# Latent attention in a two-block network: three latent products and an attention of slots over three probability tiles

### What is the reference?

```python
# columns of h @ w_in: cq 192, ckv 128, krope 32, ...
def mla_mixer(cq, ckv, krope, cos, sin, q_a_g, w_uq, kv_a_g, w_ukv, q_g, k_g):
    q = (rms_norm(cq, q_a_g) @ w_uq).reshape(B, S, 4, 96)
    kv = (rms_norm(ckv, kv_a_g) @ w_ukv).reshape(B, S, 4, 64 + 64)
    k_nope, v = jnp.split(kv, [64], axis=-1)
    k = jnp.concatenate([k_nope, krope for every head], axis=-1)
    q, k = rms_norm(q, q_g), rms_norm(k, k_g)          # then rope on the last 32 of each
    return causal_attention(q, k, v)                    # softmax(q k / sqrt(96)) v, keys up to the query
```

### What does the change do?

The 352 columns are laid out anew in memory (query 192, rotated key 32, latent of keys and values 128), so that three products of 128, 96 and 128 columns take the place of four of 128, 64, 128 and 32. ScalarE copies and squares each product after it has landed, makes the tables of the rotation between the first and the second, and TensorE sums the query's squares ahead of the last square. In the attention the probabilities alternate over three tiles, and every engine works in slots: TensorE does the scores of tile t+1, the values of t-2 and the transposes of t-1; ScalarE the copy of t-2 and the exponent of t; VectorE the scaling of t and the normalising of t-1.

```diff
--- before.py
+++ after.py
@@ -1592,7 +1592,7 @@
 def plan_mixer(k, l):
     w_in = k.ins["w_in_2"][l]
     k.want(f"small{l}", k.ins["small"][l], 1, SMALL_COLS)
-    k.want(f"mla{l}", w_in[:, 0:352], DC, 352)
+    k.want(f"mla{l}", k.ins["mla_in"][l], DC, 352)
     k.want(f"pool{l}", w_in[:, 352:608], DC, 256)
     k.want(f"conv{l}", w_in[:, 1632:2144], DC, 512)
     k.want(f"hgrn{l}", w_in[:, 608:1120], DC, 512)
@@ -1680,7 +1680,7 @@
 
 
         with k.stage(7) as (block, landed, product_ready, act_done, dve_done, sums_ready, dve_step, act_step):
-            AP_ = Phases(act_done, ["latents", "squares", "devs", "tables"])
+            AP_ = Phases(act_done, ["tables", "query_squares", "squares", "devs"])
             VP = Phases(dve_done, ["turns", "normed"])
 
             @block.sync
@@ -1692,40 +1692,41 @@
             def _(pe):
                 k.loaded(pe, n0)
                 w = k.chunk(n0)
-                for out, lo, size in ((k.ps[:, 0, :], 0, 128), (k.ps[0:64, 1, :], 128, 64), (k.ps[:, 2, :], 192, 128),
-                                      (k.ps[64:96, 3, :], 320, 32)):
+                for out, lo, size in ((k.ps[:, 0, :], 0, 128), (k.ps[0:96, 1, :], 128, 96), (k.ps[:, 2, :], 224, 128)):
                     for c in range(DC):
                         last = pe.matmul(out, w[:, c, lo:lo + size], k.A[:, c, :], start=(c == 0), stop=(c == DC - 1))
                     last.then_inc(product_ready, 1)
+                AP_.wait(pe, 0, "query_squares")
+                pe.matmul(k.ps[:, 4, :], k.ones[:, :], k.C[:, 0, :], start=True, stop=False)
+                pe.matmul(k.ps[:, 4, :], k.ones[0:64, :], k.C[0:64, 1, :], start=False, stop=True).then_inc(sums_ready, 1)
                 AP_.wait(pe, 0, "squares")
-                pe.matmul(k.ps[:, 4, :], k.ones[:, :], k.C[:, 0, :], start=True, stop=False)
-                pe.matmul(k.ps[:, 4, :], k.ones[0:64, :], k.C[0:64, 1, :], start=False, stop=True)
                 pe.matmul(k.ps[:, 5, :], k.ones[:, :], k.C[:, 2, :], start=True, stop=True).then_inc(sums_ready, 1)
 
             @block.scalar
             def _(act):
-                act.wait_ge(product_ready, 3)
+                act.preload_act_table_set(SILU)
+                act.wait_ge(product_ready, 1)
                 act.activation(cq[0], k.ps[:, 0, :], ACT.Copy)
-                act.activation(cq[1], k.ps[0:64, 1, :], ACT.Copy)
-                act.activation(ckv, k.ps[:, 2, :], ACT.Copy)
-                act.wait_ge(product_ready, 4)
-                for h in range(MLA_H):
-                    ins = act.activation(key[h][64:96, :], k.ps[64:96, 3, :], ACT.Copy)
-                AP_.last(ins, "latents")
                 act.activation(k.C[:, 0, :], k.ps[:, 0, :], ACT.Square)
-                act.activation(k.C[0:64, 1, :], k.ps[0:64, 1, :], ACT.Square)
-                AP_.last(act.activation(k.C[:, 2, :], k.ps[:, 2, :], ACT.Square), "squares")
-                act.wait_ge(sums_ready, 1)
-                act.activation(k.C[:, 3, :], k.ps[:, 4, :], ACT.Ln, bias=col(k, "eps", 0), scale=1.0 / 192).then_inc(act_step, 1)
-                act.activation(k.C[:, 4, :], k.ps[:, 5, :], ACT.Ln, bias=col(k, "eps", 0), scale=1.0 / 128).then_inc(act_step, 1)
-                act.wait_ge(act_step, 2)
-                act.activation(k.C[:, 3, :], k.C[:, 3, :], ACT.Exp, scale=-0.5)
-                AP_.last(act.activation(k.C[:, 4, :], k.C[:, 4, :], ACT.Exp, scale=-0.5), "devs")
-                act.preload_act_table_set(SILU)
                 VP.wait(act, 0, "turns")
                 act.activation(rope[:, 1, :], k.C[0:QK, 5, :], ACT.Sin, scale=TURN)
                 AP_.last(act.activation(rope[:, 0, :], k.C[0:QK, 6, :], ACT.Sin, scale=-TURN,
                                         bias=col(k, "half_pi", 0, QK)), "tables")
+                act.preload_act_table_set(LOG_EXP)
+                act.wait_ge(product_ready, 2)
+                AP_.last(act.activation(k.C[0:64, 1, :], k.ps[0:64, 1, :], ACT.Square), "query_squares")
+                act.activation(cq[1], k.ps[0:64, 1, :], ACT.Copy)
+                for h in range(MLA_H):
+                    act.activation(key[h][64:96, :], k.ps[64:96, 1, :], ACT.Copy)
+                act.wait_ge(product_ready, 3)
+                AP_.last(act.activation(k.C[:, 2, :], k.ps[:, 2, :], ACT.Square), "squares")
+                act.activation(ckv, k.ps[:, 2, :], ACT.Copy)
+                for n, size in enumerate((192, 128)):
+                    act.wait_ge(sums_ready, n + 1)
+                    act.activation(k.C[:, 3 + n, :], k.ps[:, 4 + n, :], ACT.Ln, bias=col(k, "eps", 0), scale=1.0 / size).then_inc(act_step, 1)
+                act.wait_ge(act_step, 2)
+                act.activation(k.C[:, 3, :], k.C[:, 3, :], ACT.Exp, scale=-0.5)
+                AP_.last(act.activation(k.C[:, 4, :], k.C[:, 4, :], ACT.Exp, scale=-0.5), "devs")
 
             @block.vector
             def _(dve):
@@ -1799,7 +1800,6 @@
 
             @block.scalar
             def _(act):
-                act.preload_act_table_set(LOG_EXP)
                 def take(i):
                     t, h, x = of(i)
                     act.wait_ge(product_ready, i + 1)
@@ -1850,8 +1850,11 @@
 
 
     with ExitStack() as own:
-        mx = own.enter_context(k.nc.sbuf_tensor(f"softmax_stats{l}", [P, 2, 4], F32))
+        mx = own.enter_context(k.nc.sbuf_tensor(f"softmax_stats{l}", [P, 3, 4], F32))
         todo = [(h, qt) for h in range(MLA_H) for qt in range(TC)]
+        count = len(todo)
+        prob = [k.tmp[:, 0, :], k.tmp[:, 1, :], k.C[:, 2, :]]
+        keys = lambda i: P * (todo[i][1] + 1)
         with k.stage(9) as (block, scores_ready, scaled, probs_ready, probs_scaled, turned, turned_copied, out_ready, dve_step, copied):
             @block.sync
             def _(sp):
@@ -1866,6 +1869,14 @@
                     pe.matmul(k.ps[:, i % 2, 0:P * (qt + 1)], q[h][0:QK, qt * P:(qt + 1) * P], key[h][0:QK, 0:P * (qt + 1)],
                               start=True, stop=True).then_inc(scores_ready, 1)
 
+                def turn(i):
+                    pe.wait_ge(probs_scaled, i + 1)
+                    if i >= 2:
+                        pe.wait_ge(turned_copied, i - 1)
+                    for j in range(todo[i][1] + 1):
+                        ins = pe.transpose(k.ps[:, 2 + i % 2, j * P:(j + 1) * P], prob[i % 3][:, j * P:(j + 1) * P], k.ident[:, :])
+                    ins.then_inc(turned, 1)
+
                 def weigh(i):
 
                     h, qt = todo[i]
@@ -1877,35 +1888,33 @@
                     ins.then_inc(out_ready, 1)
 
                 scores(0)
-                for i, (h, qt) in enumerate(todo):
-                    if i + 1 < len(todo):
-                        scores(i + 1)
-                    pe.wait_ge(probs_scaled, i + 1)
-                    if i >= 2:
-                        pe.wait_ge(turned_copied, i - 1)
-                    for j in range(qt + 1):
-                        ins = pe.transpose(k.ps[:, 2 + i % 2, j * P:(j + 1) * P], k.tmp[:, i % 2, j * P:(j + 1) * P], k.ident[:, :])
-                    ins.then_inc(turned, 1)
-                    if i:
-                        weigh(i - 1)
-                weigh(len(todo) - 1)
+                for t in range(count + 2):
+                    if t + 1 < count:
+                        scores(t + 1)
+                    if t >= 2:
+                        weigh(t - 2)
+                    if 1 <= t <= count:
+                        turn(t - 1)
 
             @block.scalar
             def _(act):
+                def exps(i):
+                    act.wait_ge(scaled, i + 1)
+                    s = prob[i % 3][:, 0:keys(i)]
+                    act.activation(s, s, ACT.Exp, bias=mx[:, i % 3, 0:1], accum_out=mx[:, i % 3, 1:2]).then_inc(probs_ready, 1)
+
                 def copy_turned(i):
                     act.wait_ge(turned, i + 1)
                     if i >= 2:
                         act.wait_ge(out_ready, i - 1)
-                    n = P * (todo[i][1] + 1)
-                    act.activation(k.tmp[:, 2 + i % 2, 0:n], k.ps[:, 2 + i % 2, 0:n], ACT.Copy).then_inc(turned_copied, 1)
-                for i, (h, qt) in enumerate(todo):
-                    act.wait_ge(scaled, i + 1)
-                    s = k.tmp[:, i % 2, 0:P * (qt + 1)]
-                    act.activation(s, s, ACT.Exp, bias=mx[:, i % 2, 0:1], accum_out=mx[:, i % 2, 1:2]).then_inc(probs_ready, 1)
-                    if i:
-                        copy_turned(i - 1)
-                copy_turned(len(todo) - 1)
-                act.wait_ge(out_ready, len(todo))
+                    act.activation(k.tmp[:, 2 + i % 2, 0:keys(i)], k.ps[:, 2 + i % 2, 0:keys(i)], ACT.Copy).then_inc(turned_copied, 1)
+
+                for t in range(count + 2):
+                    if t >= 2:
+                        copy_turned(t - 2)
+                    if t < count:
+                        exps(t)
+                act.wait_ge(out_ready, count)
                 for j in range(2):
```

(38 more changed lines are left out.)

### What did one profiled run look like?

The page is one execution under the profiler, slowest core; times in us unless marked ns, Lnnn a source line. Parts: engine busy times, 40 slices in busy tenths (PEclk is TensorE's granted clock), DMA queues, the critical chain, the costliest instruction groups (busy, mean ns, idle before and its releaser), DMA issues. The chain is left out here.

```text
span 4385.1 us, 49555 instructions
## 1 busy us (share of the span) xinstructions
PE 3617.0 (82%) x20416; PEld 1903.8 (43%) x20416; DVE 1369.8 (31%) x2292; ACT 727.9 (17%) x1285; POOL 81.2 (2%) x68
## 2 busy tenths in 40 slices
PE   8998569979788888999768487999967666699996
PEld 3433344434377733444234345545432343454553
DVE  1113541121166514561235812101123285311111
ACT  0002321010233301000420211111113121111110
POOL 0000000000011100000000000000000000000000
PEclk9999779989989999999869588999987786799998
DMA  4221112131311034660102024999960110199996
GB/s 150 77 91 48 38 59 72 39 103 58 123 40 45 18 110 172 249 241 30 53 1 77 39 78 201 428 429 429 429 258 0 58 58 4 75 404 430 429 429 284
DMA packets 130036, 696.67 MB, mean 159 GB/s; under 512 B 13072, under 2 KB 18704, under 8 KB 99664
## 3 DMA queue, kind: packets, MB, share of 16 engines
q1 hardware_dynamic: 110176, 650.13, 36.9%
q10 hardware_dynamic: 17392, 35.85, 2.2%
q0 software_dynamic: 2304, 8.39, 0.5%
HBM read 652.91 MB, written 41.42 MB: 158 GB/s over the span
## 5 line engine op out<-in xcount | busy, mean ns | idle before, releaser
L190 PE MATMUL banks<-work_a,weight_ring 128*128 128x512 f32 x1280 | 565.7, 603 | 60.9 <-PEq L140 37.1
L190 PE MATMUL banks<-residual,weight_ring 128*128 128x512 f32 x1280 | 563.0, 602 | 44.6 <-PEq L140 44.6
L2589 PE MATMUL banks<-weight_ring,work_c 128*64 128x512 f32 x2240 | 493.5, 593 | 25.1 <-DMA weight_ring<-in_w 23.3
L190 PEld LDWEIGHTS banks<-work_a,weight_ring 128*128 128x128 f32 x1280 | 247.2, 194 | 378.9 <-issue 355.2
L190 PEld LDWEIGHTS banks<-residual,weight_ring 128*128 128x128 f32 x1280 | 246.0, 193 | 356.8 <-issue 356.8
L190 PE MATMUL banks<-work_b,weight_ring 128*128 128x512 f32 x768 | 334.3, 592 | 4.9 <-DVE work_b L412 3.0
L2589 PEld LDWEIGHTS banks<-weight_ring,work_c 128*64 128x64 f32 x2240 | 176.6, 137 | 334.1 <-issue 287.0
L2578 PE MATMUL banks<-tmp,work_b 128*128 128x128 f32 x2368 | 277.1, 278 | 34.4 <-DVEq L2671 34.4
L2578 PEld LDWEIGHTS banks<-tmp,work_b 128*128 128x128 f32 x2368 | 270.0, 194 | 63.1 <-DVEq L2671 34.7
L2604 PE MATMUL banks<-weight_ring,tmp 128*64 128x512 f32 x1120 | 248.0, 594 | 29.0 <-ACT tmp L2636 29.0
L2679 DVE TENSOR_TENSOR tmp<-tmp,banks 128x512 f32<-128x512 f32 x35 | 37.9, 1082 | 725.0 <-PE banks L2589 725.0
(11 more groups left out here) (532 smaller groups left out, 3779.0 us busy)
## 6 DMA issues: line engine op xcount, KB each, us to landing
weight_ring<-in_w SPq DMA_DIRECT2D x210, 2048.0 KB, 17.6
weight_ring<-in_conv_w_in SPq DMA_DIRECT2D x16, 2048.0 KB, 12.8
work_b<-in_w_ada_chunks SPq DMA_DIRECT2D x12, 2048.0 KB, 7.6
work_c<-in_w_ada_chunks SPq DMA_DIRECT2D x12, 2048.0 KB, 7.5
expert_rows<-work_c ACTq DMA_DIRECT2D x35, 512.0 KB, 10.2
weight_ring<-in_ple_gate SPq DMA_DIRECT2D x8, 2048.0 KB, 9.9
weight_ring<-in_rwkv_w_rkvz SPq DMA_DIRECT2D x8, 2048.0 KB, 8.8
rwkv_scratch<-tmp ACTq DMA_DIRECT2D x48, 256.0 KB, 2.0
```

Of the source, the lines that this page charges most:

```text
L190: last = pe.matmul(bank, w[:, c, m:m + size], src[:, c, :], start=(c == 0), stop=(c == kc - 1))
L2589: ins = pe.matmul(k.ps[side[h], 2 + j, :], xb[:, c, side[h]], slots[j][h][:, c, :], start=(c == 0), stop=(c == DC - 1))
```

### How long did it take before?

| | us |
|---|---|
| median of three runs | 4387.7 (4382.03 to 4391.13) |
| the profiled execution | 4386.89 |
| its span in the trace | 4385.1 |
| PE busy | 3617.0 (82%) |
| DVE busy | 1369.8 (31%) |
| ACT busy | 727.9 (17%) |
| latents, first layer | 2130.9 to 2175.1 |
| attention, first layer | 2214.1 to 2294.7 |

### What happened to the run time?

The kernel now needs 2.4% less time.

The changed kernel takes 4281.1 us (median of four runs, 4273.55 to 4286.51) against 4386.97 us for the kernel before in the same comparison: ratio 0.9758, 95% interval 0.9739 to 0.9777, 106 us less. The profiled execution took 4278.93 us.

What follows compares the result with a forecast made beforehand. The chain through PE, ScalarE and VectorE was taken to set the time. Savings of 13 us in latents and 40 us in attention, in two layers, sum to 106 us: 4387.7 to 4282 us, range 4256 to 4312 us.

Steps and rivals of the forecast that it cites:

- Nothing else waits there, so what the stages save reaches the end: Latents, heads and attention: no large transfers run beside them, so the savings, 2 x (13 + 40) = 106 us, should reach the end.
- Latents, 13 us a layer: Latents stage of each layer, 44.2 us before: fewer products, hidden copies and squares, and a shorter tail save 13 us.
- The products: Latents on PE: the fourth product goes, 16 of 64 instructions in 30.26 us, saving some 7 us.
- the copies and squares: Latents: copies between last product and sums, and two of three squares, move under the products, saving some 3 us.
- the query's sum beside the last square: Latents: the query's sum runs while the last square is taken, saving 1 to 2 us.
- the table load and the sines leaving the tail: End of the latents: the table load (1.28 us) and the sines move out of the tail, saving 1 to 2 us.
- Attention, 40 us left, VectorE with its gaps about 30: Attention of each layer, 80.6 us before: steps overlap, the busiest engine sets the pace, VectorE needs about 30, 40 us expected.
- The clock as a mixture, about 40: Attention on PE: dense work takes 43 to 50 us at low clock, 25 to 30 at full; a mixture gives 40.
- its branch at the lower level: Attention if PE's clock stays at its lower level: some 52 us a layer, total time about 4306 us.
- The strongest way to the other side: Attention copies hold up the next exponent, tiles still cost 5 us, and re-laid weights land late: about 4390 us.

### Why was the prediction right, and which of its terms were not?

**Main cause.** The change took 106 us off because the attention of each layer went from 79.5 and 82.0 us to 38.4 and 38.6. In the kernel before TensorE issued the scores of a tile behind the transposes and the values of earlier ones, and VectorE, which needs the scores for its next step, waited for them 97.3 us over the 32 tiles; afterwards it waited 9.1 us. TensorE's scores now run two tiles ahead of its transposes in place of one, and a third probability tile keeps VectorE from waiting for the transposes instead. The order of the instructions on ScalarE and VectorE is the same in both kernels. With the new latents and the old attention the kernel took 4363.7 us, so the attention gave 83 of the 106 us. With three tiles but the old order it took 4357.1 us: the tile alone gives nothing measurable. With the new order but two tiles, 4302.8 us: the order alone gives 61 us, and the tile 22 more once the order is there. Where the values stand counts only while the scores are one tile ahead: in the old order with two tiles, moving the values ahead of the transposes took the kernel to 4324.3 us, 39 us less; with the scores two tiles ahead, moving them back behind the transposes left the time as it was (4279.3 us, each attention under 4 us longer). Part of these gains is TensorE's clock, which rose with the order (below).

**Nothing else waits there, so what the stages save reaches the end: right.** The stages saved 27.2 + 84.5 = 111.7 us, and the span went from 4385.1 to 4277.1, 108.0; the rest is the scatter of the unchanged stretches. The prediction had 26 + 80 = 106. That the whole came out within 1 us of the time is partly luck: both parts were a little too small, two terms of the latents were off in opposite directions, and unchanged stretches vary by several us.

**Latents, 13 us a layer: right in size (13.8 and 13.4), wrong in one of its terms.** The first layer's 44.46 us, from the first product to the next stage's first, fall into four parts. The products went from 30.26 to 22.92 us, 7.3, said to be 7. The idle time between the last product and the first sum, 3.7 us, went. The sums over partitions took 2170.06 - 2164.88 = 5.2 us and now 2150.73 - 2147.56 = 3.2. For these two parts together, 5.7 us, the prediction had 4 to 5: some 3 for the copies and squares, 1 to 2 for the query's sum beside the last square. What it did not have is the clock. Both kernels run the same three pairs of instructions back to back; before, behind the idle 3.7 us, two of the pairs ran at a granted 0.50 and took 2.07 us each, and right behind the products, at 1.00, a pair takes 1.02 to 1.12 us. That is the 2.0 us which the sums lost. From there to the next stage it was 5.3 us and is 4.7, and about 0.6 of it comes from the query's logarithm, which no longer stands between the last sum and the logarithm of the other latent. Here the prediction put 1 to 2 us down to the table load and the sines leaving the tail, and this is the term that failed: they were worth at most 0.2. Before, the second sine ended at 2175.06 us, and VectorE's last normalising, which the next stage waits for too, at 2174.85. The load of 1.28 us ran beside VectorE's work and set nothing. (The Trainium skill, ScalarE: Activation LUTs, What ACT_TABLE_LOAD costs, gives about 1283 ns for such a load, and the trace agrees, 1.28 us.)

**Attention, 40 us left, VectorE with its gaps about 30: right.** Four tiles take 7.9 us in the steady part, 31 us for sixteen. The stage is 0.8 us for the first scores, 32.3 us in which VectorE is at work (2195.02 to 2227.27 us), and 5.4 us of copies, transposes and values of the last tiles, which nothing overlaps: 38.4 us. (The 54.20 us that the prediction took for TensorE's busy time came from a window which ran on into the next stage; in the attention itself it was 50.59.)

**The clock as a mixture, about 40: right; its branch at the lower level was not reached.** The granted clock went from 0.55 to 0.81 over the stage. The prediction said that if it stayed low the attention would keep 52 us, as TensorE would then set the pace. No run held the clock low under the new order for a whole stage, so that price stays untested, but the traces of the changed kernel point its way. The first layer's first 13 us (0.50 for ten of them), four tiles in the middle at 1.00, and the second layer's first 13 us, all at 0.50:

```profile
2194.20:2207.40 13.20, 13.00 (x45) 7.17 (x46) 9.08 (x24) 5.12 (x16) 0.00 (x0) 0.62 0.01 2
2211.20:2219.00 7.80, 6.84 (x40) 4.12 (x39) 6.05 (x17) 4.03 (x12) 0.00 (x0) 1.00 0.00 0
3293.10:3306.30 13.20, 13.05 (x36) 7.26 (x36) 7.98 (x22) 4.71 (x15) 0.00 (x0) 0.50 0.00 0
```

At the pace of the stretch at 1.00, and with 0.8 us for the first scores, VectorE's 9.08 us would take 12.5 us and its 7.98 us 11.1, so the low clock cost 0.7 us in the first layer and 2.1 in the second. The loss comes late, once the first tiles are through and TensorE has values to do as well: at 0.50 it was busy 13.05 of the second layer's 13.20 us, and VectorE waited for the scores again:

```profile
3301.00 0.29 DVE L1932 SCALAR_TENSOR_TENSOR tmp<-banks,weight_ring 128x128 f32<-128x128 f32 x1 [0.22 <-DVE work_c L1941]
...
3306.84 0.56 DVE L1932 SCALAR_TENSOR_TENSOR tmp<-banks,weight_ring 128x384 f32<-128x384 f32 x1 [2.22 <-PE banks L1869]
```

From the one scaling to the other are two tiles, 5.84 us; the same two take 3.40 at 1.00 (2210.91 to 2214.31 us). An estimate of the floor: one transpose took 0.48 us at 0.50 and four in a row 1.12, so 0.21 us a piece of 128 columns; four tiles are 50 such pieces (20 of scores, 10 of transposes, 20 of values), 10.7 us, sixteen 43 us, more than VectorE's 31.

**What the prediction left out.** It priced the clock for the new order alone; in the old order the clock was itself a large cost. One more product per tile, into a bank that nothing reads, lifted the granted clock from 0.55 to 0.95 and took 51 us off the kernel with the new latents (4363.7 to 4312.8 us), 36 of them in the two attentions, while the old order stayed. Those 36 us are more than a third of the 83 that the new attention gave, but the two don't add: under the new order the clock rises without a filler. With the filler's clock at 0.95 and the changed kernel's at 0.81, the new order with its third tile is still worth 61.7 - 38.4 = 23 us a layer. (The Trainium skill, TensorE: Matmul & The Clock Gate, What's actually happening, says that the default state is throttled and that activity releases the throttle; these traces agree, with 0.50 where the engine waited between short groups and 1.00 with one more product in each gap.)

**The strongest way to the other side** was that each waiting copy on ScalarE would hold up the next exponent, and that the re-laid weights would land late. Neither came. The order of copies and exponents on ScalarE is the one of the kernel before, so there was nothing new to hold them up, and the first product of the latents waited 8.03 us in both kernels. The exponents waited 10.0 us for the scaling in the first layer (9.1 in the tiles of `tmp`, 0.9 in the third), 7.6 of them ahead of the first tile, where it had been 52.2. After:

```profile
ACT tmp L1904 <- DVEq L1935: 9.1, 4, 7.6
...
ACT work_c L1904 <- DVEq L1935: 0.9, 2, 0.5
```

and before:

```profile
ACT tmp L1904 <- DVEq L1931: 52.2, 16, 7.6
```

### What carries over to other kernels?

Where one engine does several steps of a tile with another engine's steps between, look for the step that the pace-setting engine waits for and let it run far enough ahead that a whole tile of that engine's work lies between; then count the buffers that this needs. Here the lead alone gave 61 us, the third buffer 22 more on top of it, and the buffer without the lead nothing measurable. An edit that takes other work out of the way of that step can give a good part of the same (39 us here) while the lead is short. Estimate the stage afterwards as the busy time of the engine that will set the pace, with its gaps, plus what stands ahead of its first and behind its last piece of work. If TensorE runs at its lower granted clock with gaps between short groups, part of the cost is the clock, and one filler product in the gap tells how much.

### What did the runs show of the hardware?

- More work on TensorE made the kernel faster. In the attention before, TensorE was counted busy 50.6 of 79.5 us with waits of at most 2.3 us between its groups, and the granted clock was 0.55, at 0.50 for many tiles on end. With one more product of 128x512 per tile it was 0.95, and the stage took 61.7 us.
- One stretch outside the changed stages looked different with one more product per tile: between 225 and 250 us behind the first attention the granted clock was 0.87 where the kernel without it had 0.57, and the stretch between the layers was 9 us shorter. No run tells whether the added product is behind either, or the scatter of the next point.
- The unchanged stretches of these kernels, near 985 and 945 us long, varied between 978.9 and 990.4 and between 940.3 and 950.8 us. A difference of less than 10 us between two profiled executions of this kernel says little by itself; the changed stages have to be read one by one.
